# A two-layer streaming encoder on eight cores: reordering its opening and filling TensorE's waits

## The edit

It does seven things.

- GpSimd waits for the first finished operand tile before it issues its first loads and the copies of the old caches; x, the constants for the sums and the first weights are loaded without them.
- The first norm's gains (16 columns) are loaded after the first weight panel, by themselves; the rest of the vector constants follows the four weight panels.
- In the first norm VectorE adds the eight squares (into a spare buffer), and TensorE sums over channels with one product where it had eight.
- ScalarE takes the root after one weight copy, where it had four and two waits for constants; VectorE makes one low part of weights ahead of the norm, where it had three.
- Only the last 288 of the 448 columns are inverted, scaled and split at first.
- The other 160 columns (new step "rest") are handled between panels 4 and 12 of the layer; the key panel waits for them.
- TensorE runs products of the ones matrix by the identity (128 columns, fp32) that nobody reads: 12 and 8 around the first sum, 24 after the last sum of layer 0's second norm and 24 after that of layer 1's first norm.

```diff
+FIRST_N = GLU_N[0]
+REST_AFTER = 4
+KEEP_BUSY = {(0, 0): 12, (0, 1): 8, (0, 2): 24, (1, 1): 24}
@@ schedule
             for m in range(KT):
-                steps += [("sq", l, 1, m), ("sqsum", l, 1, m)]
-            steps.append(("norm", l, 1, None))
-        for kind, m in head:
+                steps.append(("sq", l, 1, m))
+            steps += [("sqsum", l, 1, KT - 1), ("norm", l, 1, None)]
+        for i, (kind, m) in enumerate(head):
             panel(l, kind, m)
+            if l == 0 and REST_AFTER <= i <= REST_AFTER + KT:
+                steps.append(("rest", l, i - REST_AFTER, None))
@@ sync
         for p in range(RAWS):
             sp.dma_start(raw[:, p, :], weights[p, :, :]).then_inc(*up(f"w_in{p}", p, 16))
-        sp.dma_start(vec[:, :], vecs).then_inc(*up("vec_in", 0, 16))
+            if p == 0:
+                sp.dma_start(vec[:, 0:2 * KT], vecs[:, 0:2 * KT]).then_inc(*up("gain_in", 0, 16))
+        sp.dma_start(vec[:, 2 * KT:], vecs[:, 2 * KT:]).then_inc(*up("vec_in", 0, 16))
@@ gpsimd
+        pool.wait_ge(*upto("operand_lo", ((0, 1), 0)))
+        ready()
         pool.dma_start(ks_old, ck).then_inc(*up("old_out", 0, 16))
@@ tensor
+        def keep_busy(l, a):
+
+            for i in range(KEEP_BUSY.get((l, a), 0)):
+                T.matmul(PS[:, B_TURN[0], 0:STREAM], ones, ident, start=True, stop=True)
@@
+                if l == 0 and a == "k":
+                    pe.wait_ge(*upto("rest_lo", KT - 1))
@@
-                if (l, a, b) == (0, 1, 0):
+                if (l, a) == (0, 1):
                     pe.wait_ge(*upto("con_in", 0))
+                    keep_busy(0, 0)
+                    pe.wait_ge(*upto("sq_added", KT - 1))
+                    T.matmul(PS[:, B_OUT, 0:n], ones, nt[:, 2, 0:n], start=True, stop=True).then_inc(*up("sq_sum", (l, a, b)))
+                    keep_busy(0, 1)
+                    continue
@@
                 T.matmul(PS[:, B_OUT, 0:n], ones, sq[:, b % 2, 0:n], start=b == 0, stop=b == KT - 1).then_inc(*up("sq_sum", (l, a, b)))
+                if b == KT - 1:
+                    if (l, a) in KEEP_BUSY:
+                        pe.wait_ge(*upto(*turned_out(0, len(UNITS[0]) - 1)))
+                    keep_busy(l, a)
@@ scalar
                 if (l, a) == (0, 1):
-                    for p in range(AHEAD + 1):
-                        weights_hi(p)
-                    act.wait_ge(*upto("vec_in", 0))
-                    act.wait_ge(*upto("con_in", 0))
+                    weights_hi(0)
                 act.wait_ge(*upto("sq_sum", (l, a, KT - 1)))
@@
                 A.activation(rstd[:, 0:n], PS[:, B_OUT, 0:n], ACT.Sqrt, bias=eps, scale=1.0 / D).then_inc(*up("rms", (l, a)))
+                if (l, a) == (0, 1):
+                    weights_hi(1)
+                    act.wait_ge(*upto("gain_in", 0))
@@
+                if (l, a) == (0, 1):
+                    for p in range(2, AHEAD + 1):
+                        weights_hi(p)
+                    act.wait_ge(*upto("vec_in", 0))
+            elif step == "rest":
+
+                if a < KT:
+                    act.wait_ge(*upto("rest_scaled", a))
+                    A.activation(xh[:, a, 0:XW[0] - FIRST_N], nt[:, a % 3, 0:XW[0] - FIRST_N], ACT.Identity, bias=0.0,
+                                 scale=col(l, "g1", a)).then_inc(*up("rest_hi", a))
@@ vector
+            elif step == "sq" and (l, a) == (0, 1):
+                if b:
+                    dve.wait_ge(*upto("sq", (l, a, b)))
+                    if b >= 2:
+                        dve.wait_ge(*upto("sq_added", b - 1))
+                    before = sq[:, 0, :] if b == 1 else nt[:, 2, :]
+                    V.tensor_tensor(nt[:, 2, :], before, sq[:, b % 2, :], ALU.add).then_inc(*up("sq_added", b))
+            elif step == "rest":
+                w = XW[0] - FIRST_N
...
+                    V.tensor_tensor(nt[:, m % 3, 0:w], X1[:, m, 0:w], rstd[:, 0:w], ALU.mult).then_inc(*up("rest_scaled", m))
+
+                if a == 0:
+                    V.reciprocal(rstd[:, 0:w], rstd[:, 0:w]).then_inc(*up("inv_rest", 0))
...
+                    V.scalar_tensor_tensor(xl[:, m, 0:w], nt[:, m % 3, 0:w], col(l, "g1", m), f(xh[:, m, 0:w]), ALU.mult, ALU.subtract).then_inc(*up("rest_lo", m))
             elif step == "norm":
+                n = norm_n(l, a)
                 if (l, a) == (0, 1):
-                    for p in range(AHEAD):
-                        weights_lo(p)
-                    dve.wait_ge(*upto("vec_in", 0))
-                    dve.wait_ge(*upto("xm_in", 0))
-                n = norm_n(l, a)
+                    weights_lo(0)
+                    n = FIRST_N
@@
-                V.reciprocal(rstd[:, 0:n], rstd[:, 0:n]).then_inc(*up("inv_rms", (l, a)))
+                late_columns = slice(XW[0] - n, XW[0]) if (l, a) == (0, 1) else slice(0, n)
+                V.reciprocal(rstd[:, late_columns], rstd[:, late_columns]).then_inc(*up("inv_rms", (l, a)))
@@
+                if (l, a) == (0, 1):
+                    for p in range(1, AHEAD):
+                        weights_lo(p)
+                    dve.wait_ge(*upto("vec_in", 0))
+                    dve.wait_ge(*upto("xm_in", 0))
```

More of the change, by code:

```diff
@@ L541, in _ @@
                 if l == 0:
-                    pool.wait_ge(*upto("operand_lo", ((l, 1), KT - 1)))
+                    pool.wait_ge(*upto("rest_lo", KT - 1))
                 else:
@@ L758, in _ @@
                     if l == 0:
-                        act.wait_ge(*upto("operand_lo", ((l, 1), KT - 1)))
+                        act.wait_ge(*upto("rest_lo", KT - 1))
                     A.activation(nt[:, 0, 0:n], ps, ACT.Copy).then_inc(*up(*free))
@@ L824, in _ @@
                     act.wait_ge(*upto("resid", (l - 1 if a == 1 else l, a, b)))
-                if b >= 2:
+                if (l, a) == (0, 1):
+                    if b >= 2:
+                        act.wait_ge(*upto("sq_added", max(b - 2, 1)))
+                elif b >= 2:
                     act.wait_ge(*upto("sq_sum", (l, a, b - 2)))
@@ L846, in _ @@
                 A.activation(rstd[:, 0:n], PS[:, B_OUT, 0:n], ACT.Sqrt, bias=eps, scale=1.0 / D).then_inc(*up("rms", (l, a)))
+                if (l, a) == (0, 1):
+                    weights_hi(1)
+                    act.wait_ge(*upto("gain_in", 0))
                 if l == 0:
-                    g = "g1" if a == 1 else "g2"
+                    g, n = ("g1", FIRST_N) if a == 1 else ("g2", n)
                     for m in range(KT):
@@ L927, in _ @@
                             act.wait_ge(*upto("scores", (l, len(UNITS[l]) - 1)))
-                        act.wait_ge(*upto("sq_sum", (l, 1, KT - 2 + m) if m < 2 else (l, "ln", m - 2)))
+                        act.wait_ge(*upto("sq_sum", (l, 1, KT - 1) if m < 2 else (l, "ln", m - 2)))
                         A.activation(sq[:, m % 2, 0:n], acc(l)[:, m, :], ACT.Square).then_inc(*up("sq", (l, "ln", m)))
@@ L1145, in _, with rest_scaled @@
                     tap(l, m, k)
+            elif step == "sq" and (l, a) == (0, 1):
+                if b:
+                    dve.wait_ge(*upto("sq", (l, a, b)))
+                    if b >= 2:
+                        dve.wait_ge(*upto("sq_added", b - 1))
[3 more added lines that the diff above has]
+                w = XW[0] - FIRST_N
+                def rest_scaled(m):
+                    if m >= 3:
+                        dve.wait_ge(*upto("rest_lo", m - 3))
+                    elif m == 0:
+                        dve.wait_ge(*upto("operand_lo", ((l, 1), KT - 1)))
+                    V.tensor_tensor(nt[:, m % 3, 0:w], X1[:, m, 0:w], rstd[:, 0:w], ALU.mult).then_inc(*up("rest_scaled", m))
+                if a == 0:
+                    V.reciprocal(rstd[:, 0:w], rstd[:, 0:w]).then_inc(*up("inv_rest", 0))
+                    dve.wait_ge(*upto("inv_rest", 0))
+                if a < KT:
+                    rest_scaled(a)
+                if a:
+                    m = a - 1
+                    dve.wait_ge(*upto("rest_hi", m))
+                    V.scalar_tensor_tensor(xl[:, m, 0:w], nt[:, m % 3, 0:w], col(l, "g1", m), f(xh[:, m, 0:w]), ALU.mult, ALU.subtract).then_inc(*up("rest_lo", m))
             elif step == "norm":
+                n = norm_n(l, a)
                 if (l, a) == (0, 1):
-                    for p in range(AHEAD):
-                        weights_lo(p)
-                    dve.wait_ge(*upto("vec_in", 0))
-                    dve.wait_ge(*upto("xm_in", 0))
-                n = norm_n(l, a)
+                    weights_lo(0)
+                    n = FIRST_N
                 dve.wait_ge(*upto("rms", (l, a)))
@@ L1167, in _ @@
                     continue
-                V.reciprocal(rstd[:, 0:n], rstd[:, 0:n]).then_inc(*up("inv_rms", (l, a)))
+                late_columns = slice(XW[0] - n, XW[0]) if (l, a) == (0, 1) else slice(0, n)
+                V.reciprocal(rstd[:, late_columns], rstd[:, late_columns]).then_inc(*up("inv_rms", (l, a)))
                 dve.wait_ge(*upto("inv_rms", (l, a)))
```

(4 more changed lines are left out.)

## What the kernel has to compute

```python
def rmsnorm(x, g):
    xf = x.astype(jnp.float32)
    y = xf * lax.rsqrt(jnp.mean(xf * xf, axis=-1, keepdims=True) + NORM_EPS)
    return (y * g.astype(jnp.float32)).astype(x.dtype)

def trunk_layer(x, pos, attend, sc_hist, cf_hist, ffn_hist, p):
    xn = rmsnorm(x, p['norm1_g'])
    proj = xn @ p['w_in']
    q, k, v, sc_b, sc_c, sc_h, cf_a, cf_gate, gate_pre = jnp.split(proj, IN_SPLITS, axis=-1)
    ...
    glu = cf_a * jax.nn.sigmoid(cf_gate)
    ...
    x = x + (g_attn * y_attn + g_sc * y_sc + g_cf * y_cf) @ p['w_o']
    h = rmsnorm(x, p['norm2_g']) @ p['w_up']
    ...
    x = x + (jax.nn.silu(hg) * hu) @ p['w_down']
```

## The kernel as it stood

| | us |
|---|---|
| median of 3 runs (1090.1 to 1091.81) | 1091.46 |
| the profiled execution's own time | 1091.66 |
| its span, slowest core (core 7) | 1089.9 |
| spans of the other cores | 1084.4 to 1088.3 |
| busy: TensorE, VectorE, ScalarE, GpSimd | 961.1, 653.7, 416.4, 403.0 |
| mean granted TensorE clock, core 7 (1 is full) | 0.935 |

### Profiler output for the unedited kernel

One profiled execution on the slowest core, in us unless ns is written; L12 is line 12 of the kernel. 1 busy time (PEld: TensorE's weight loads), 2 busy tenths in 40 slices (PEclk: granted clock), 3 DMA queues, 4 the chain that ended last, 5 costly groups with the idle time before them and its releaser, 6 DMA issues.

```text
span 1089.9 us, 19375 instructions; the slowest of 8 cores (1084.4 to 1089.9 us)
## 1 busy us (share of the span) xinstructions
PE 961.1 (88%) x7298; PEld 908.6 (83%) x7298; DVE 653.7 (60%) x1447; ACT 416.4 (38%) x939; POOL 403.0 (37%) x581
## 2 busy tenths in 40 slices
PE   3899548898997988898999999789799998999995
PEld 1799537776897978898999998689788998999995
DVE  2647997676699645548878677754645521143342
ACT  3433135666434374445545555101242023121120
POOL 3003999999970002211232223113888700000001
PEclk8799869999898998998999999889899998999997
DMA  9354233333247535643565665568566996979970
GB/s 262 108 167 136 78 85 109 97 97 96 82 126 180 166 98 155 181 134 100 166 214 167 190 178 167 194 204 259 178 213 213 281 241 210 291 224 308 280 253 12
DMA packets 53244, 188.02 MB, mean 173 GB/s; under 512 B 6836, under 2 KB 7167, under 8 KB 53077
## 3 DMA queue, kind: packets, MB, share of 16 engines
q1 hardware_dynamic: 51264, 183.35, 55.7%
q0 software_dynamic: 1888, 3.44, 1.2%
HBM read 185.83 MB, written 1.06 MB: 171 GB/s over the span
## 4 chain that ended last, share of the span: by engine, by line
PE 72%; DVE 18%; ACT 3%; issue 3%; DMA 3%; SPq 1%; POOL 0%; DVEq 0%; ACTq 0%; POOLq 0%
PE ps L619 28%; PE ps L625 13%; PE ps L626 12%; PE ps L627 12%; DVE w_lo L951 3%; DVE acc_short L959 3%; PE ps L709 2%; DMA frame_mask<-in_xmask 2%; PE ps L685 1%; DVE normed L979 1%; DMA w_slots<-in_weights 1%; PE ps L696 1%; PE ps L639 1%; PE ps L653 1%; DVE tmp L1120 1%
## 5 line engine op out<-in xcount | busy, mean ns | idle before, releaser
L625 PE MATMUL ps<-xn_hi_lo,w_hi 128*128 128x258 f32 (+3 forms) x944 | 282.6, 299 | 27.2 <-DVE xn_hi_lo L1196 16.6
L626 PE MATMUL ps<-xn_hi_lo,w_hi 128*128 128x258 f32 (+3 forms) x944 | 277.6, 294 | 0.0
L627 PE MATMUL ps<-xn_hi_lo,w_lo 128*128 128x258 f32 (+3 forms) x944 | 277.0, 293 | 0.0
L619 PE MATMUL ps<-xn_whole,w_slots 128*128 128x128 f32 (+2 forms) x1888 | 229.3, 283 | 9.3 <-DVE xn_whole L1161 7.8
L619 PEld LDWEIGHTS ps<-xn_whole,w_slots 128*128 128x128 f32 x1888 | 225.0, 197 | 13.4 <-issue 12.1
L951 DVE TENSOR_TENSOR w_lo<-w_slots,w_hi 128x1024 fp32r<-128x1024 f32 (+1 forms) x143 | 180.1, 1260 | 88.5 <-ACT w_hi L720 88.1
L720 ACT ACTIVATE w_hi<-w_slots 128x1024 fp32r<-128x1024 f32 (+1 forms) x174 | 181.9, 1048 | 124.9 <-PE ps L627 106.2
L625 PEld LDWEIGHTS ps<-xn_hi_lo,w_hi 128*128 128x128 f32 x944 | 185.2, 196 | 37.0 <-issue 22.1
L626 PEld LDWEIGHTS ps<-xn_hi_lo,w_hi 128*128 128x128 f32 x944 | 185.7, 197 | 0.3
L627 PEld LDWEIGHTS ps<-xn_hi_lo,w_lo 128*128 128x128 f32 x944 | 185.1, 196 | 0.2
L565 POOL TENSOR_TENSOR w_lo<-w_slots,w_hi 128x1024 fp32r<-128x1024 f32 (+1 forms) x31 | 77.1, 2487 | 285.3 <-ACT w_hi L720 285.3
(11 more groups left out here) (148 smaller groups left out, 948.5 us busy)
## 6 DMA issues: line engine op xcount, KB each, us to landing
w_slots<-in_weights SPq DMA_DIRECT2D x316, 512.0 KB, 4.7
w_slots<-in_weights SPq DMA_DIRECT2D x32, 448.0 KB, 4.3
x_layer<-in_xt SPq DMA_DIRECT2D x4, 448.0 KB, 8.4
vec<-in_vecs SPq DMA_DIRECT2D x1, 808.0 KB, 19.1
q_kv<-in_types POOLq DMA_DIRECT2D x1, 516.0 KB, 6.2
cos_sin<-in_trig POOLq DMA_DIRECT2D x1, 448.0 KB, 11.1
cos_sin<-in_trig POOLq DMA_DIRECT2D x1, 392.0 KB, 7.3
out_y<-x_layer POOLq DMA_DIRECT2D x8, 39.0 KB, 1.8
```

Of the source, the lines that this page charges most:

```text
L619: end = T.matmul(out, wslot[:, slot_of(p), ch], whole(a, k), start=k == 0, stop=last)
L625: T.matmul(out, wh[:, p % WS, ch], rhs[:, branch_slot(a, k), 0, x], start=k == 0, stop=False)
L626: T.matmul(out, wh[:, p % WS, ch], rhs[:, branch_slot(a, k), 1, x], start=False, stop=False)
L627: end = T.matmul(out, wl[:, p % WS, ch], rhs[:, branch_slot(a, k), 0, x], start=False, stop=last)
```

## Timing with the edit

Faster: a run takes 1.3% less time than it did.

| | before | after |
|---|---|---|
| median of 4 runs | 1091.63 us | 1077.8 us |
| ratio of the times | | 0.9865, 95% interval 0.9835 to 0.9895 |
| span of the profiled execution, slowest core | 1089.9 us | 1073.1 us |
| mean granted clock, median core of the two dies | 0.942, 0.943 | 0.954, 0.955 |

The change made the kernel 1.35% faster. The whole change, timed again beside the kernel before, had a ratio of 0.9869 (0.985 to 0.9887).

What follows compares the result with a forecast made beforehand. It held that loads and a root waiting on weight copies and constants, then VectorE, bound the opening, not TensorE's products. Terms -8, -1, -3.2, +1.2, -2, -2 and 0 gave -15: 1076.5 us, 1071 to 1083 in 8 of 10 cases.

Steps and rivals of the forecast that it cites:

- The root 8 us earlier: Opening: GpSimd's early loads leave x's way and the root loses the wait for constants, starting near 16 us: -8 us.
- Reciprocal -1, tiles -3.2: Opening, VectorE: the reciprocal shrinks to 288/448, -1 us; eight tile pairs shrink from 1.25 to about 0.85 us, -3.2.
- Two low parts of weights behind the tiles, +1.2: Opening: lower halves of weights 1 and 2 stand behind the tiles, one in front of TensorE: +1.2 us.
- Unread products lift the clock beforehand, -2 on the second panel: Second panel, read as half clock (20 products in 4.83 us): unread products lift the clock beforehand, -2 us.
- The two later waits, -2 together: Behind the two later waits the clock is at 0.50 for a while, VectorE pacing most of the first: -2 us together.
- No date behind the opening, so the gain carries to the end: Behind the opening: a queue of TensorE and VectorE work with no fixed date, so the gain should carry to the end.
- The clock as the loss: Elsewhere on TensorE: lower granted clock, 1.5% of 961 busy us, gives back 14 us, time 1091 us; slower given 0.02.
- the clock term: Second panel: unread products bring full clock beforehand, -2 us.

## Looking back

### Why the prediction was right, and where its steps missed

**The cause.** The kernel is 1.35% faster (ratio 0.9865, 0.9835 to 0.9895) because its first products start earlier and its first panel is paced faster: by the median core the first product starts at 19.75 us where it started at 30.5, and the key panel is copied at 79.1 us where it was at 92.15. Three parts make that gain, each undone by itself: with GpSimd's loads issued from the start again the key copy comes 3.95 us later, with the root put back behind four weight copies and the constants 4.65 us, with all 448 columns normalised at once 3.65 us. Added up that is 12.25 of the 13.05 us. That the parts add up so was not tried, as none were undone together, and neither was the rest by itself, above all the sum of squares on VectorE. Of the unread products on TensorE the opening's gave nothing, and the later ones some 1.4 us at the end of the kernel.

**The root 8 us earlier: right.** It went from 24.2 to 15.25 us, 8.95 us, of which 3.85 us are the earlier arrival of x (last square 15.95 to 12.1). The step had GpSimd's loads in x's way: with them back, the last square starts at 15.65 us.

**Reciprocal -1, tiles -3.2: right in kind, the tiles a little too large.** The reciprocal went from 2.95 to 1.95 us. From the root to the first product it took 6.3 us and takes 4.5, which leaves 0.8 us beside the reciprocal; from the first product to the second panel it took 8.5 us and takes 6.7. So the tiles gave 2.6 us.

**Two low parts of weights behind the tiles, +1.2: too large.** The step took the whole 1.2 us of one such part as a wait, but TensorE works off its last tile in that time. With the opening's unread products taken away, TensorE waited for the part on all eight cores, and the second panel started 1.19 us behind VectorE's last split; with the low parts back in front of the norm it was 0.56 us: 0.6 us where the clock is full. In the kernel after this wait shows on three cores; on the other five TensorE, at half clock in its last tiles, comes to the second panel 0.2 to 0.4 us behind the low part by itself.

**Unread products lift the clock beforehand, -2 on the second panel: wrong.** This is the step that failed, and in two ways. The second panel before took 3.84 us where a panel at full clock takes 3.17, so there were only 0.67 us to win; the stretch of 20 products in 4.83 us that the step was read from belongs for 3.1 of its 5 us to the first panel, most of which VectorE paced. And the products did not win it. With the opening's unread products taken away the second panel took 3.28 us, against 3.29 in the kernel after, and the key panel was copied at 79.0 us, against 79.25 with them on the same chip. On six of eight cores they give full clock to the start of the first panel, which cannot use it; TensorE then shows gaps (busy 1.41 of 2.00 us on core 2), the clock falls at some 23 us and is back at 26.4. Without them the same panel at half clock leaves no gaps in the profile, and full clock comes at 24.4 us on that core. The second panel could not start earlier for it: it then waited for VectorE's low part of its weights.

**The two later waits, -2 together: about 1.4 us, and only on some cores.** Behind layer 0's second norm the clock stays at 1.00 with the unread products and is at 0.50 without, on every core. On five of eight cores that made no difference: the fifth panel started 18.1 us behind the root either way. On the other three it started 0.3 to 1.0 us later without them, and the next norm's root came 214.6 to 214.8 us behind this one where it was 211.5 to 212.2 with them. Behind layer 1's first norm the 24 products end 2.4 us before the first real one. On six cores of the kernel after the clock was at 0.50 in the panel as before, and they gave nothing; on two it stayed at 1.00, and the fifth panel started 11.8 us behind the root for 13.0. By the median core of all runs the kernel is 13.6 us ahead of the kernel before with them and 12.2 us without any, a rough figure, as single runs scatter by up to 1.7 us. The ratio with none of the unread products in the kernel, 0.9868 (0.9821 to 0.9914), is not told apart from that of the whole change; a gain of 1 to 2 us lies within these intervals.

**No date behind the opening, so the gain carries to the end: right.** The lead is 13.05 us at the key panel, 12.5 at layer 0's second norm, 13.6 at layer 1's first norm and 14.8 at the last root. GpSimd's later set-up held nothing up: its first addition of a tap starts at 88.1 us on core 2, and had started at 101.6 on core 7 before. At the very end, by the median core of all runs, undoing a part costs 4.0 us of the 13.6 (GpSimd's loads), 4.3 (the root) and 2.6 (the columns); the single traces give 2.2, 2.85 and 1.5 us at the last root, but two traces of the same kernel differ by 1.8 us there.

**The clock as the loss: it did not come.** The way to the other side was a lower granted clock elsewhere. The mean rose, from 0.942 to 0.954 on the median core. Without any unread product it was still 0.949 to 0.953 by core, but that mean is too high: it counts the opening as full clock, where the products show half (on core 2 up to 24.4 us). That the gain is not a higher clock shows in the places: 10.75 of the 14.8 us are there before the first product that is read, and from the second panel to the key panel it was 53.15 us and is 52.65.

The sum by the key panel was forecast at -13.0 and measured at -13.05. That it fits so well is partly luck: the clock term was 1.45 us too large and the tiles' 0.6, while the root gave 0.95 us more than forecast and the 1.2 us of the low parts did not come on top (what they cost is already in the tiles' 2.6).

### What to carry to other kernels

Look at what releases the first link of a chain at the opening. A root that waited for loads it didn't read cost some 5 us here, and loads that are needed late but run beside those needed first cost 4; work split by columns let the first consumer start on what it reads for 3.65 us more. Filling TensorE's waits with unread products gave some 1.4 us of 13.6 here, in two later waits and each time on a part of the cores; in the opening, before a panel that VectorE paced, it brought the full clock to where it could not be used. Before paying for a clock, see whether the engine that it speeds up is the one that sets the pace, and look at all cores: one core's trace showed no gain at a wait where another's showed 1.2 us.

### What the runs showed of the hardware that was not expected

The column of the granted clock was wrong in the opening of a trace, before its first recorded change of clock. In the kernel without unread products the profile gives 1.00 for 22 to 24 us of core 2, while its products of 288 columns last 0.44 us and follow each other by 0.24 us, which is half clock; at full clock they last 0.29 us and follow by 0.13. The Trainium skill ("TensorE: Matmul & The Clock Gate", section "Seeing it yourself") warns that the trace's clock events can be unreliable and should be checked against another measure; here the durations of the products are that measure.

The clock fell not only in idle waits. It fell in a panel of real products at full clock whose pace VectorE set (busy 1.41 and 1.70 of 2.00 us on core 2 of the kernel after, then 0.50), while in the kernel without unread products the same panel, begun at half clock and busy 2.00 of 2.00 us, was followed by its rise. Behind layer 0's second norm a panel with gaps of like size (busy 1.84 and 1.63 of 2.00 us) kept full clock. After a wait of 2.4 us behind the unread products of layer 1's first norm the clock was at half on six cores of the kernel after and at full on two. What sets these cases apart was not tried.
